# A limit of four expert rows under way, and another order of the first loads

### Which function is being tuned?

```python
# first block, layer i (DEPTH = 4)
h = h + 0.5 * swiglu(rms_norm(h, norm_ffn1[i]), ffn1_w_gate_up[i], ffn1_w_down[i])
h = h + mix(rms_norm(h, norm_mix[i]))
h = h + 0.5 * swiglu(rms_norm(h, norm_ffn2[i]), ffn2_w_gate_up[i], ffn2_w_down[i])
...
# second block, layer i (DEPTH_2 = 2), the expert stage
v1, i1 = lax.top_k(s1, PEER_TOPK)
v2, i2 = lax.top_k(s2, PEER_TOPK)
cand = (v1[..., :, None] + v2[..., None, :]).reshape(T, PEER_HEADS, PEER_TOPK * PEER_TOPK)
sc, ci = lax.top_k(cand, PEER_TOPK)
...
ub = jnp.take(u, eb, axis=0)
hb = jax.nn.gelu(jnp.einsum('tkd,td->tk', ub, xb), approximate=False)
vb = jnp.take(v, eb, axis=0)
return jnp.einsum('tk,tkd->td', gb * hb, vb)
```

### What does the change do?

Three things are changed. GpSimd waits, before it issues a row, until the row four places ahead of it in ROWS has landed. The 22 small parameter loads move from the head of ScalarE's queue to GpSimd's queue, behind GpSimd's work for the first norm. Of the first feed-forward layer's panels, the first two wide ones are issued before the first two deep ones.

```diff
+ROWS_UNDER_WAY = 4
...
                     head = 4 if ph.at.get("wide", 0) == 0 else 3
-                    for s in range(head):
+                    if head == 4:
+                        load_wide(ph, (0, 0), gate_up(0))
+                        load_wide(ph, (1, 1), gate_up(1))
+                        load_deep(ph, (0, 0), down)
+                        load_deep(ph, (1, 1), down)
+                    for s in range(2 if head == 4 else 0, head):
                         step(s, s)
...
-            def param(dst, src):
-                act.dma_start(dst, src, allow_slow_non_contiguous=True).then_inc(S["params"], 16)
-                n[0] += 16
             act.dma_start(resid[:], A["x"][0].rearrange("(t p) d -> p t d", p=P)).then_inc(S["x_in"], 16)
-            param(posi[:], A["positions_2"].rearrange("a (t p) -> p (a t)", p=P))
...
-            param(gate_bias[:], A["gla_b_gate_2"].rearrange("l p -> p l"))
...
                         pool.wait_ge(S[name], per * i + count)
+                    if k >= ROWS_UNDER_WAY:
+                        ahead, loads = row_loads(i, k - ROWS_UNDER_WAY)
+                        pool.wait_ge(row_in[ahead], 16 * loads)
                     slot, _ = row_loads(i, k)
                     G.indirect_dma_start(
...
+            def small_inputs():
...
+                def param(dst, src):
+                    pool.dma_start(dst, src, allow_slow_non_contiguous=True).then_inc(S["params"], 16)
+                param(posi[:], A["positions_2"].rearrange("a (t p) -> p (a t)", p=P))
...
+                param(gate_bias[:], A["gla_b_gate_2"].rearrange("l p -> p l"))
+
             for ph in phases:
+                if ph.n == 1:
+                    small_inputs()
                 if ph.kind in NORMS:
```

More of the change, by code:

```diff
@@ L1194, in move @@
                 return A_(dst, src, ACT.Copy)
-            def rows(ap):
-                return ap.partition_broadcast(P)
-            n = [0]
-            def param(dst, src):
-                act.dma_start(dst, src, allow_slow_non_contiguous=True).then_inc(S["params"], 16)
-                n[0] += 16
-            act.dma_start(resid[:], A["x"][0].rearrange("(t p) d -> p t d", p=P)).then_inc(S["x_in"], 16)
-            param(posi[:], A["positions_2"].rearrange("a (t p) -> p (a t)", p=P))
[L1206 to L1215, removed]
-            param(gate_bias[:], A["gla_b_gate_2"].rearrange("l p -> p l"))
+            act.dma_start(resid[:], A["x"][0].rearrange("(t p) d -> p t d", p=P)).then_inc(S["x_in"], 16)
             def norm(ph):
@@ L2362, in gather, with rows @@
                     ).then_inc(row_in[slot], 16)
+            def small_inputs():
+                def rows(ap):
+                    return ap.partition_broadcast(P)
+                def param(dst, src):
+                    pool.dma_start(dst, src, allow_slow_non_contiguous=True).then_inc(S["params"], 16)
+                param(posi[:], A["positions_2"].rearrange("a (t p) -> p (a t)", p=P))
+                param(mla_gain[:, 0:Q_RANK], rows(A["mla_q_norm"][0]))
+                param(mla_gain[:, Q_RANK:], rows(A["mla_kv_norm"][0]))
+                for i in range(DEPTH2):
+                    param(diff_gain[:, i], rows(A["diff_norm_2"][i]))
+                    param(gla_gain[:, i], rows(A["gla_norm_2"][i]))
+                    for m, nm in enumerate(("lam_q1_2", "lam_k1_2", "lam_q2_2", "lam_k2_2")):
+                        param(lam_rows[:, i, m], rows(A[nm][i]))
+                    param(gate2[:, i], A["gla_w_gate2_2"][i])
+                    for c in range(2):
+                        param(conv_taps[:, i, c], A["conv_w_2"][i].rearrange("j (c p) -> c p j", p=P)[c])
+                param(gate_bias[:], A["gla_b_gate_2"].rearrange("l p -> p l"))
             for ph in phases:
+                if ph.n == 1:
+                    small_inputs()
                 if ph.kind in NORMS:
```

### What does the profiler show before the change?

One profiled execution on the slowest core, in us unless ns is written; L12 is line 12 of the kernel. 1 busy time (PEld: TensorE's weight loads), 2 busy tenths in 40 slices (PEclk: granted clock), 3 DMA queues, 4 the chain that ended last, 5 costly groups with the idle time before them and its releaser, 6 DMA issues.

```text
span 4041.4 us, 46311 instructions
## 1 busy us (share of the span) xinstructions
PE 3064.3 (76%) x17630; PEld 2408.9 (60%) x17630; DVE 2516.4 (62%) x4383; ACT 1122.0 (28%) x1549; POOL 1031.1 (26%) x1111
## 2 busy tenths in 40 slices
PE   7999999989999899999999964333346983343334
PEld 6997999969999589999797661111113661111111
DVE  4555455555555555555554578778784668778786
ACT  3334333333333243333433231111111321111110
POOL 0000000000000000000000046666664036666665
PEclk9999999999999999999999987766678996777678
DMA  5543555615545155553455279999999269999998
GB/s 182 183 159 110 188 174 184 215 62 170 185 168 183 65 173 184 180 200 118 136 184 186 85 258 363 362 367 371 373 363 340 86 238 353 376 352 365 369 369 336
DMA packets 415044, 940.97 MB, mean 233 GB/s; under 512 B 27889, under 2 KB 211217, under 8 KB 414865
## 3 DMA queue, kind: packets, MB, share of 16 engines
q0 software_dynamic: 150048, 546.37, 35.7%
q1 hardware_dynamic: 259744, 390.09, 28.3%
q10 hardware_dynamic: 5072, 2.12, 0.2%
HBM read 937.45 MB, written 1.05 MB: 232 GB/s over the span
## 4 chain that ended last, share of the span: by engine, by line
PE 58%; DVE 27%; issue 5%; another core or an unknown queue 4%; POOL 3%; ACT 1%; DMA 1%; ACTq 1%; DVEq 0%; POOLq 0%
PE pair L667 14%; PE pair L668 14%; PE pair L669 14%; DVE wide_ring L2187 9%; DVE pair L2227 6%; PE pair L722 4%; PE pair L743 4%; DVE deep_ring L2187 3%; POOL wide_ring L2359 2%; PE pair L728 1%; DVE xn L1633 1%; POOL deep_ring L2359 1%; DVE resid L1670 1%; ACTq L1202 1%
## 5 line engine op out<-in xcount | busy, mean ns | idle before, releaser
L667 PE MATMUL pair<-x_hi,wide_hi 128*128 128x256 f32 x3328 | 943.6, 284 | 8.7 <-issue 4.9
L669 PE MATMUL pair<-x_hi,wide_lo 128*128 128x256 f32 x3328 | 941.7, 283 | 0.0
L668 PE MATMUL pair<-x_lo,wide_hi 128*128 128x256 f32 x3328 | 941.7, 283 | 0.0
L1176 PE MATMUL pair<-wide_ring,arena 128*128 128x512 f32 x816 | 436.6, 679 | 659.9 <-issue 360.2
L1538 DVE TENSOR_TENSOR wide_lo<-wide_ring,wide_hi 128x2048 fp32r<-128x2048 f32 x228 | 522.1, 2290 | 480.8 <-ACT wide_hi L1269 475.7
L1176 PEld LDWEIGHTS pair<-wide_ring,arena 128*128 128x128 f32 x816 | 166.5, 217 | 927.7 <-issue 849.8
L2338 POOL TENSOR_TENSOR small<-small,minus_half 128x1 f32<-128x1 f32 (+2 forms) x42 | 28.2, 672 | 2467.8 <-DVE small L1656 2201.9
L667 PEld LDWEIGHTS pair<-x_hi,wide_hi 128*128 128x128 f32 x3328 | 638.4, 192 | 15.0 <-DVE x_lo L1649 8.4
L668 PEld LDWEIGHTS pair<-x_lo,wide_hi 128*128 128x128 f32 x3328 | 638.5, 192 | 2.6
L669 PEld LDWEIGHTS pair<-x_hi,wide_lo 128*128 128x128 f32 x3328 | 638.4, 192 | 0.0
L1269 ACT ACTIVATE wide_hi<-wide_ring 128x2048 fp32r<-128x2048 f32 x228 | 436.0, 1912 | 484.6 <-DMA wide_ring<-in_ffn_w_gate_up 317.6
(11 more groups left out here) (302 smaller groups left out, 4423.6 us busy)
## 6 DMA issues: line engine op xcount, KB each, us to landing
wide_ring<-in_ffn_w_gate_up SPq DMA_DIRECT2D x176, 1024.0 KB, 9.4
deep_ring<-in_ffn_w_down SPq DMA_DIRECT2D x88, 1024.0 KB, 5.0
wide_ring<-in_sb_w_qkv SPq DMA_DIRECT2D x12, 2048.0 KB, 12.4
wide_ring<-in_w_in SPq DMA_DIRECT2D x12, 2048.0 KB, 9.7
wide_ring<-in_peer_w_q SPq DMA_DIRECT2D x8, 2048.0 KB, 13.2
wide_ring<-in_moba_w_qkv SPq DMA_DIRECT2D x6, 2048.0 KB, 12.2
deep_ring<-in_sb_w_o SPq DMA_DIRECT2D x8, 1024.0 KB, 7.5
deep_ring<-in_w_out SPq DMA_DIRECT2D x8, 1024.0 KB, 7.6
```

The costliest lines, as they stand in the source:

```text
L667: mm(o, w[0], x[0], start=start, stop=False, skip_group_check=True)
L668: mm(o, w[0], x[1], start=False, stop=False, skip_group_check=True)
L669: return mm(o, w[1], x[0], start=False, stop=stop, skip_group_check=True)
L1176: ins = mm(acc[t][h][:, :], pk_diag[:, s % 2, k], row_at(ph, row)[:, h * 512:(h + 1) * 512], start=first, stop=last, skip_group_check=True)
```

### What were the times without the change?

| what | value |
|---|---|
| time, median of 3 runs | 4043.8 us (4042.42 to 4050.56) |
| profiled execution: its own time | 4043.16 us |
| profiled execution: span of the trace | 4041.4 us |
| busy share: TensorE, VectorE, ScalarE, GpSimd | 76%, 62%, 28%, 26% |
| HBM read | 937.45 MB |
| software DMA queue (the gathered rows) | 546.37 MB, 35.7% of 16 engines' span |
| chain that ended last | PE 58%, DVE 27%, issue 5%, another core or an unknown queue 4%, POOL 3% |

### Faster or slower?

Change in run time: +4.4%.

The changed kernel takes 4227.61 us (median, 4219.74 to 4231.21), the kernel before on the same chip 4049.38 us: a ratio of 1.0441, 95% interval 1.043 to 1.0453. It is 4.4% slower, where 0.5% faster was forecast.

What follows compares the result with a forecast made beforehand. The prediction took the start and the two expert stages to bound the kernel where the change acts. It summed 4043.8 - 13 (start) - 8 (expert rows and waits) to about 4023 us, with a range of 3975 to 4062 us.

Steps and rivals of the forecast that it cites:

- The step that failed: Expert rows: four rows at 1.3 us make a 5.2 us round, above 4.6 us for an unqueued row; DMA engines stay nearly full.
- The second term, waits on an unknown queue: Expert stages' chain: if these waits stand behind rows, one row less under way shortens each by up to 1.3 us; -8 us counted.
- The first term, the start: Kernel start: moving small loads off ScalarE's queue, which holds everything 14.7 us, takes back 13 us; panels compete with x.
- The strongest other side: Expert rows: added wait leaves bubbles, 0.05 us on each of 1,024 rows or 51 us, ending about 4082 us; slower 0.22.

### Why was the prediction wrong?

**The main cause.** The limit of four rows under way made the gathers slower: 221 rows instead of 252 in the same 360 us of an expert stage, 1.63 us a row instead of 1.43 us. Over 1,024 rows that is 0.2 x 1,024 = 205 us by this stretch; in the profiled executions the two stages with the mixer between them took 196.6 us more. With the limit alone taken out the kernel took 4045.44 us instead of 4227.61 us, which shows that all of the loss is the limit's. It isn't the price of one more semaphore wait: with a limit of 12 every row has that wait as well, and the kernel took 4039.77 us. GpSimd now waits 355 us for landings, and while it waits it issues nothing; VectorE's waits for a landed row went from 33 us to 498 us.

**The step that failed.** The prediction compared a round of four rows at the pace of 1.3 us, 5.2 us, with the time of one row without a queue, estimated at 4.6 us, and concluded that the DMA engines stay nearly full. Two things were wrong in it.

- The reaction was left out. From a landing to the start of the next issue GpSimd takes 0.76 us in the rounds of the chain. A row alone takes 4.3 us to land, as the run with one row under way showed, so its round is 5.07 us, and four rows share it at 1.27 us each. The pace in the prediction was 1.3 us: there was next to no reserve left.
- The time of one row alone was used for a row with three others under way. Landing came to 4.3, 4.5, 5.1 and 5.8 us with limits of one, two, three and four rows, worked out from the rows issued in 360 us, so the round with four is 6.52 us and not 5.07 us. The DMA engines did stay nearly full by their busy share, 0.91 instead of 0.96, but moved 322 GB/s instead of 363 GB/s. The estimate for a lone row was good, even too long; it answered a question that the kernel doesn't ask. The trace of before had the right number in it: the last row of the last stage landed 6.39 us after its issue began, and the prediction took a part of that for a queue that a limit would shorten.

For a transfer that GpSimd issues, the Trainium skill, "DMA: Bandwidth & Descriptors", section "Anatomy of one DMA — SWDGE (gpsimd) path", gives about 2.0 us, setup included, and the bytes over 436 GB/s: an estimate of 3.2 us for 512 KB. A lone row measured 4.3 us from the start of its issue, 1.1 us more; GpSimd's issue of a gathered row takes 0.94 us, which would make up most of it, but no run here tells whether the 2.0 us holds it already. The same page of the Trainium skill, section "Latency and other measured facts", puts HBM's access latency at 0.2 us on average and 2 us at high load; the growth from 4.3 to 5.8 us goes that way, but no run here tells how much of it is that. The packets of 4 KB that make up a row took a median of 0.16 us in the traces, with one row under way and with four.

**Why landing grows.** This was not settled. A row has landed when the last of 16 signals has come, so a late one holds the whole row. The traces show where the time goes: from one row under way to four the mean to the first signal of a row grows from 3.68 to 4.11 us, and from the first signal to the last from 0.59 to 1.58 us. So about 1.0 us of the 1.4 us is that some of the 16 signals come late. Why they do, no run isolated.

**The second term, waits on an unknown queue.** The prediction guessed that these waits, 4% of the chain, stand behind queued rows, so that one row less under way shortens them, and counted 8 us of gain with wide doubt. Limits of 6 and 12 rows, which rarely bind, left them at 4% and 5%, and without a limit they were 4%. With a limit of four they are gone from the whole trace and not only from the chain: VectorE had 164 us of them before and GpSimd 80.6 us, after the change neither had any, and with limits of one to three there were none either. That fits the guess that they shrink with fewer rows under way, but what it gave back is buried under GpSimd's 355 us of waits for landings. What these waits are was not found.

**The first term, the start, was right in its mechanism and at the place where it acts.** The small loads had held ScalarE's queue until 23.1 us. Without them the first product of the first matrix started at 22.07 us instead of 34.86 us, 12.8 us earlier, against 13 us predicted. The time that the prediction held back for the panels was spent on one: x landed as fast as before (7.8 us beside 7.7 us), but ScalarE then waited 4.50 us for the first weight panel. The expert stages began 11.7 us earlier. With this part of the change alone the kernel took 4045.44 us and was 0.21% faster (interval 0.11% to 0.30%), about 8.5 us, so the kernel's time did not gain the whole 13 us. Why is not shown; in the profiled execution the expert stages began 13.7 us earlier and took 15 us longer than in that of the kernel before, one execution of each.

**The strongest other side** was named, bubbles that the added wait leaves, but sized at 0.05 us a row; the bubbles measured 0.2 us a row.

### What carries over to other kernels?

A limit on transfers under way sets a pace of its own: the round from issue over landing and reaction, divided by the limit. Take the landing time from a stretch where as many transfers are under way as the limit allows, add the reaction of the issuing engine, and compare with the pace the kernel runs at; where the two are close the limit costs, and here a limit of six rows instead of four made the difference between 4.4% slower and 0.3% faster. Small loads ahead of a queue's first needed work are worth moving; the gain is read from the first instruction that waits for nothing but the queue's issues.

### What was not expected of the hardware?

- A gathered row of 512 KB took 4.3 us from issue to landing alone and 5.8 us with a limit of four, though the DMA engines moved only 322 GB/s at that (before, stretches of 2 to 5 us at 412 GB/s were seen). Most of the growth lies between the first and the last of a row's 16 signals.
- Throughput by the limit of rows under way: 104, 199, 267, 322 GB/s for one to four, and 366 GB/s for six. The second row nearly doubles the first one's rate, the fourth adds 55 GB/s, about half of what the first gave, and four are not enough.
- VectorE and GpSimd had waits of up to 7.3 us with no releaser in the profile, 164 us and 80.6 us in all, some of VectorE's on its own step before. They stand in every run without a limit or with one of 6 or 12 rows, at 363 GB/s and more in the stretch compared, and in none with one to four rows, at 322 GB/s and less.
